# Order of work between the passes of a two-layer encoder trunk: conversions, bias table, reciprocal roots, norms, pooled products and last rows

**Trace summary.** How to read it: one execution, slowest core, us unless ns; L and a number is a source line. 1 busy time by engine, 2 the same in 40 slices (tenths; PEclk the granted TensorE clock), 3 DMA queues, 4 the chain that set the end, 5 groups by cost and what they waited for, 6 DMA issues and landing times.

```text
span 3379.2 us, 56676 instructions; the slowest of 8 cores (3356.7 to 3379.2 us)
## 1 busy us (share of the span) xinstructions
PE 3270.8 (97%) x18000; PEld 1458.6 (43%) x18000; DVE 2031.9 (60%) x3244; ACT 1508.9 (45%) x2322; POOL 1208.8 (36%) x965
## 2 busy tenths in 40 slices
PE   7999989989999999998999999998999999999998
PEld 3444434434444444443444444433444444444443
DVE  4666654637547556463567666767475575674665
ACT  4767643414224234242777777773242232332321
POOL 5555523415234334240000000001364463562655
PEclk9999999999999999999999999999999999999999
DMA  9799898788697797594244444446553553553552
GB/s 169 166 177 206 183 220 245 211 215 222 188 232 214 196 234 222 168 238 179 107 155 170 171 153 146 150 163 215 205 206 128 190 215 119 190 205 129 192 179 91
DMA packets 109071, 622.18 MB, mean 184 GB/s; under 512 B 12432, under 2 KB 16784, under 8 KB 60304
## 3 DMA queue, kind: packets, MB, share of 16 engines
q1 hardware_dynamic: 101616, 551.27, 48.3%
q0 software_dynamic: 7168, 67.29, 15.1%
HBM read 590.89 MB, written 144.18 MB: 218 GB/s over the span
## 4 chain that ended last, share of the span: by engine, by line
PE 86%; DMA 3%; ACT 2%; issue 2%; DVE 2%; SPq 2%; POOL 1%; DVEq 0%; ACTq 0%; POOLq 0%
PE psb L332 36%; PE psb L522 17%; PE psb L340 9%; PE psb L544 6%; PE psb L556 3%; PE psb L571 3%; DMA ring<-wc 2%; PE psb L683 2%; PE psb L446 2%; PE psb L500 2%; PE psb L669 1%; PE psb L353 1%; PE psb L641 1%; PE psb L646 1%; PE psb L675 1%
## 5 line engine op out<-in xcount | busy, mean ns | idle before, releaser
L332 PE MATMUL psb<-xb,ring 128*128 128x512 bf16 x6368 | 1400.6, 382 | 38.2 <-DMA ring<-wc 19.3
L332 PEld LDWEIGHTS psb<-xb,ring 128*128 128x128 bf16 x6368 | 623.2, 98 | 795.9 <-issue 65.9
L847 ACT ACTIVATE cb<-psb,zero,vec 128x512 f32<-128x512 f32 x352 | 273.4, 777 | 1131.7 <-PE psb L332 1130.7
L522 PE MATMUL psb<-ring,gbuf 128*128 128x512 bf16 x2640 | 574.4, 380 | 10.2 <-DMA ring<-wc 10.2
L1289 POOL TENSOR_TENSOR rs<-mv,epst 128x1 f32<-128x1 f32 x128 | 38.4, 300 | 1440.4 <-DVE mv L963 1440.4
L955 DVE TENSOR_TENSOR R<-R,psb 128x512 f32<-128x512 f32 x192 | 126.9, 680 | 486.5 <-PE psb L522 459.4
L522 PEld LDWEIGHTS psb<-ring,gbuf 128*128 128x128 bf16 x2640 | 258.6, 98 | 323.7 <-issue 13.9
L910 ACT ACTIVATE Pt<-psb,zero 128x1024 bf16<-128x1024 f32 (+3 forms) x312 | 328.9, 1076 | 98.3 <-PE psb L646 87.2
L1048 DVE SCALAR_TENSOR_TENSOR cb<-psb,vec,cb 128x511 f32<-128x511 f32 x352 | 263.8, 749 | 86.8 <-ACT gh L851 53.3
L1148 DVE TENSOR_TENSOR Pt<-Pt,Bt 128x1024 bf16<-128x1024 bf16 (+3 forms) x312 | 208.4, 669 | 153.0 <-ACT Pt L910 151.4
L839 ACT ACTIVATE ge<-cb,vec 128x512 f32<-128x512 f32 x352 | 253.0, 719 | 93.3 <-DVE cb L1051 92.8
(11 more groups left out here) (129 smaller groups left out, 3537.6 us busy)
## 6 DMA issues: line engine op xcount, KB each, us to landing
ring<-wc SPq DMA_DIRECT2D x304, 1024.0 KB, 6.7
res<-R SPq DMA_DIRECT2D x96, 512.0 KB, 4.9
R<-res SPq DMA_DIRECT2D x96, 512.0 KB, 6.6
wc<-wsrc POOLq DMA_DIRECT2D x46, 1024.0 KB, 15.5
xt<-xts SPq DMA_DIRECT2D x24, 1024.0 KB, 25.2
xb<-xt SPq DMA_DIRECT2D x24, 1024.0 KB, 10.4
ring<-wc SPq DMA_DIRECT2D x32, 768.0 KB, 14.4
R<-xN SPq DMA_DIRECT2D x32, 512.0 KB, 9.5
```

Of the source, the lines that this page charges most:

```text
L332: i = pe.matmul(ps[b], lhsT=w[:, kc * 512 + col:kc * 512 + col + 128], rhs=src[:, kc, :], start=kc == 0, stop=kc == 7)
L522: i = pe.matmul(ps[bs[tb]], lhsT=gbuf[:, j, tb * 128:tb * 128 + 128], rhs=slot(L)[:, j8 * 512:j8 * 512 + 512], start=j == 0, stop=j == NFF ...
L847: act.activation(out=cb[j % 3][:, :], in_=ps[b], func=AF.Identity, bias=zero[:, :], scale=vcol(dw, 2 * NFF + j)).then_inc(*c_act.up((s, t, ...
```

**Starting point.**

- time, median of 3: 3473.02 us (3387.22 to 3591.71)
- profiled execution: 3380.71 us, span of its slowest core 3379.2 us
- TensorE (PE): 3270.8 us busy, 97%
- VectorE (DVE) / ScalarE (ACT) / GpSimd (POOL): 60% / 45% / 36% busy
- PE idle, 60 to 432 us (seven tiles of pass A): 1.5 to 1.9 us in each 53 us
- PE idle, 475 to 520 us (pass B's first tile): 19.3 us, granted clock 0.79, DMA share 0.95
- PE idle, 620 to 725 us (B's second tile): 9.8 us
- PE idle, 1540 to 1620 us (B to C): 10.1 us
- PE idle, 2270 to 2360 us (C to D): 12.2 us, granted clock 0.94
- PE idle, 3325 to 3380 us (end): 11.7 us

**Computes.**

```python
# layer 0: mixer of pooled groups and a conformer convolution
u = x @ w_in                          # 1024 -> 512 pooled | 512 value | 512 gate
d = trailing_mean(a, w) - a           # four groups, w = 2, 4, 8, 16
y_a = einsum('bsgc,gcd->bsgd', d, pool_w) * pool_scale
glu = b_val * sigmoid(b_gate)
y_b = silu(layer_norm(causal_dwconv(glu, width 31)))
x = LN(alpha * x + concat([y_a, y_b]) @ w_out)
# layer 1: mixer of chunked attention, 16 heads of 64, band of 576 keys
pr = softmax(q k^T * scale + rel_bias); x = LN(alpha * x + (pr v) @ w_o)
# each layer, behind its mixer
gate, val = split(x @ w_up)           # 1024 -> 2 * 2816
ffn = (gelu(causal_dwconv(gate, width 3)) * val) @ w_down
ple = sigmoid(x @ w_gate + b) * (p @ w_proj)
x = LN(alpha * x + ffn + ple)
```

**Change tried.**

- One conversion more is issued in pass A, at three per tile and none in the last tile; the three that are left of the first twenty are each tied to a product of pass B's first tile.
- In pass A the pooled products go in front of the convolution (from the second tile on), and GpSimd forms all four pooled groups before the reciprocal roots of the tile before.
- The loads of three ring blocks go ahead of the gate's weights; the bias table is loaded in two halves in the sixth and seventh tile of pass B instead of in the second.
- VectorE's norms at the start of pass C stand behind unit 3 instead of unit 0; the roots of pass C's last tile go ahead of the scales of pass D.
- The last 128 rows are finished in two fused steps instead of three, and stored in halves.

```diff
--- before.py
+++ after.py
@@ -298,7 +298,7 @@
         to_convert = (list(range(W_B, W_B + DN)) + [W_B + WG, W_B + WG + 1, NBLK] + list(range(W_B + DN, W_B + WG))
                       + list(range(W_K, W_D + DN)) + [W_D + WG, W_D + WG + 1, NBLK + 1] + list(range(W_D + DN, W_D + WG)))
         conv_index = {blk: i for i, blk in enumerate(to_convert)}
-        EARLY = 16
+        EARLY = 17
 
         def converted(blk):
             i = conv_index[blk]
@@ -723,10 +723,13 @@
                 else:
                     for j in range(4):
                         replicate(t, j)
+                if t:
+                    pool_proj(t)
                 conv(t)
                 if t:
                     turn_all("A", t - 1, R6)
-                pool_proj(t)
+                else:
+                    pool_proj(t)
                 cstats(t, 3)
             for t in range(NT):
                 ffn("B", t)
@@ -784,6 +787,13 @@
                 act.wait_ge(*cn_dve.at((t, j, "mul")))
                 act.activation(out=ycat[:, 4 + j, :], in_=hbuf[:, j, :], func=AF.Silu, bias=vcol("conv_ln_b", j),
                                scale=vcol("conv_ln_g", j)).then_inc(*ycat_act.up((t, j)))
+
+            def take_pool(t):
+                for g in range(4):
+                    b, n = B.of(("pw", t, g))
+                    act.wait_ge(B.full[b], n + 1)
+                    act.activation(out=ycat[:, g, :], in_=ps[b], func=AF.Identity, bias=zero[:, :],
+                                   scale=vcol("pool_scale", g)).then_inc(B.free[b], 1)
 
             def mixer0(t):
                 if t:
@@ -810,6 +820,8 @@
                         if t and j == 0 and q == 0:
                             act.wait_ge(*glu4_dve.at(t - 1))
                         act.activation(out=glu4[:, j, q, 28:540], in_=ps[b], func=AF.Identity, bias=zero[:, :]).then_inc(B.free[b], 1)
+                if t:
+                    take_pool(t)
                 for j in range(4):
                     b, n = B.of(("cv", t, j))
                     act.wait_ge(B.full[b], n + 1)
@@ -821,11 +833,8 @@
                                    bias=vcol("conv_dw_b", j)).then_inc(*zb_act.up((t, j, 1)))
                 if t:
                     turned_all("A", t - 1)
-                for g in range(4):
-                    b, n = B.of(("pw", t, g))
-                    act.wait_ge(B.full[b], n + 1)
-                    act.activation(out=ycat[:, g, :], in_=ps[b], func=AF.Identity, bias=zero[:, :],
-                                   scale=vcol("pool_scale", g)).then_inc(B.free[b], 1)
+                if t == 0:
+                    take_pool(t)
 
 
             def ffn(s, t):
@@ -1149,7 +1158,7 @@
                                           in1=Bt[:, 2 * p:2 * p + 2, c0 + q0:c0 + 512], op=ALU.mult).then_inc(*pb_dve.up(n))
                         if i == 0 and t > 1 and p < 2:
                             z_norm("C", t - 2, p + 2)
-                        if i == 0 and t == 0 and p < 2:
+                        if i == 3 and t == 0 and p < 2:
                             z_norm("B", NT - 1, 2 * p)
                             z_norm("B", NT - 1, 2 * p + 1)
                         if i == 3 and t and 1 <= p < 5:
@@ -1210,14 +1219,16 @@
             def finish_block(tb):
 
                 t = NT - 1
+                dve.wait_ge(*bn_dve.at(("D", t, tb, "v")))
+                dve.wait_ge(*fin_land.at("gb"))
+                dve.scalar_tensor_tensor(out=R[tb][:, :], in0=R[tb][:, :], scalar=mv[tb][:, 0:1], in1=gfin[:, :], op0=ALU.subtract,
+                                         op1=ALU.mult).then_inc(*fin_dve.up((tb, "g")))
+                dve.wait_ge(*fin_dve.at((tb, "g")))
                 dve.wait_ge(*rs_pool.at(("D", t, tb)))
-                dve.tensor_scalar(out=R[tb][:, :], in0=R[tb][:, :], scalar1=mv[tb][:, 0:1], scalar2=rs[tb][:, :],
-                                  op0=ALU.subtract, op1=ALU.mult).then_inc(*fin_dve.up((tb, "n")))
-                dve.wait_ge(*fin_land.at("gb"))
-                dve.wait_ge(*fin_dve.at((tb, "n")))
-                dve.tensor_tensor(out=R[tb][:, :], in0=R[tb][:, :], in1=gfin[:, :], op=ALU.mult).then_inc(*fin_dve.up((tb, "g")))
-                dve.wait_ge(*fin_dve.at((tb, "g")))
-                dve.tensor_tensor(out=R[tb][:, :], in0=R[tb][:, :], in1=bfin[:, :], op=ALU.add).then_inc(*fin_dve.up((tb, "b")))
+                for h in range(2):
+                    cols = slice(h * 512, h * 512 + 512)
+                    dve.scalar_tensor_tensor(out=R[tb][:, cols], in0=R[tb][:, cols], scalar=rs[tb][:, :], in1=bfin[:, cols], op0=ALU.mult,
+                                             op1=ALU.add).then_inc(*fin_dve.up((tb, "b", h)))
 
             finish_block(3)
 
@@ -1303,12 +1314,10 @@
                     pool.wait_ge(*zh_pool.at((s, t, tb, "g")))
                     pool.tensor_tensor(out=R[tb][:, :], in0=R[tb][:, :], in1=bfin[:, :], op=ALU.add).then_inc(*zh_pool.up((s, t, tb, "b")))
 
-            def normalise(s, t, more=()):
+            def normalise(s, t):
                 rstd(s, t, 0)
                 for tb in range(1, 4):
                     rstd(s, t, tb)
-                    if tb <= len(more):
-                        convert(more[tb - 1], more[tb - 1] + 1)
                     if not rows_by_dve(s, t):
                         zhat(s, t, tb - 1)
                 if not rows_by_dve(s, t):
@@ -1353,14 +1362,15 @@
                 lo = (EARLY if t == 0 else 20 + 28 * (t - 1) // (NT - 1)) if s == "B" else 0
                 hi = 20 + 28 * t // (NT - 1) if s == "B" else 0
                 cut = [lo + (hi - lo) * k // 4 for k in range(5)]
-                convert(cut[0], cut[1])
                 if t:
+                    convert(cut[0], cut[1])
                     normalise(s, t - 1)
                     convert(cut[1], cut[2])
                 elif s == "B":
-                    normalise("A", NT - 1, range(cut[1], cut[4]))
-                else:
-                    normalise("C", NT - 1)
+                    normalise("A", NT - 1)
+                    for i in range(lo, hi):
+                        pool.wait_ge(*B.filled((s, t, "v", 9 + 4 * (i - lo))))
+                        convert(i, i + 1)
                 for tb in range(4):
                     residual(s, t, tb)
                 if t:
@@ -1397,12 +1407,11 @@
                 if t and t + 1 < NT:
                     load_xb(t + 1)
                 if t:
-                    convert(EARLY * (t - 1) // (NT - 1), EARLY * t // (NT - 1))
-                for g in range(3):
+                    convert(min(EARLY, 3 * (t - 1) * 7 // (NT - 1)), min(EARLY, 3 * t * 7 // (NT - 1)))
+                for g in range(4):
                     pool_mix(t, g)
                 if t:
                     normalise("A", t - 1)
-                pool_mix(t, 3)
             residual_scale("B")
             pool.wait_ge(*bt_exp.at(9))
             load_pb("B", 0)
@@ -1414,6 +1423,7 @@
             for t in range(1, NT):
                 for tb in range(4):
                     rstd("C", t - 1, tb)
+            normalise("C", NT - 1)
             residual_scale("D")
             pool.wait_ge(*B.filled(("pd", NT - 1, 7)))
             load_pb("D", 0)
@@ -1459,8 +1469,14 @@
                     *xt_back.up(nxb(s, t), 16))
 
             def store_r(s, t, tb):
+                if s == "D" and t == NT - 1 and tb == 3:
+                    for h in range(2):
+                        cols = slice(h * 512, h * 512 + 512)
+                        sp.wait_ge(*fin_dve.at((tb, "b", h)))
+                        sp.dma_start(out=out[tok(t, tb), cols], in_=R[tb][:, cols]).then_inc(*out_land[tb].up((t, h), 16))
+                    return
                 if s == "D":
-                    sp.wait_ge(*(fin_dve.at((tb, "b")) if t == NT - 1 and tb == 3 else zh_pool.at((s, t, tb, "b"))))
+                    sp.wait_ge(*zh_pool.at((s, t, tb, "b")))
                     sp.dma_start(out=out[tok(t, tb), :], in_=R[tb][:, :]).then_inc(*out_land[tb].up(t, 16))
                     return
                 sp.wait_ge(*(zh_dve if rows_by_dve(s, t) else zh_pool).at((s, t, tb)))
@@ -1535,9 +1551,9 @@
                     sp.wait_ge(*mix_pool.at((NT - 1, 3, "d")))
                     sp.wait_ge(*bt_back[0].at(8))
                     sp.wait_ge(*bt_back[1].at(9))
-                    load_gate("B")
                     for i in range(7, 10):
                         ring_load(W_B + UP + i)
+                    load_gate("B")
                     for tb in range(4):
                         store_r("A", NT - 1, tb)
                     for tb in range(4):
@@ -1565,10 +1581,10 @@
                     else:
                         load_xb("C", 0)
                     ring_load(W_B + UP + 10)
-                    if t == 1:
-                        for h in range(2):
-                            src = btx.rearrange("p (g n) -> p g n", g=16)
```

(7 more changed lines are left out.)

**Predicted.** TensorE was taken to bound the kernel, busy 3271 of 3379 us. From 3381 us, -48 between the passes and +32 in pass A summed to 3365; it predicted 3368 us, range 3322 to 3425.

**Outcome.** Change in run time: +0.81%.

The kernel became 0.8% slower: 3415.72 us (median of 4 runs, 3413.79 to 3417.44), ratio to the kernel before 1.0081 with a 95% interval of 1.0057 to 1.0105. The median of before is higher (3431.09 us), since some of its runs were disturbed by a slower state that the chip has for any kernel; the ratio compares undisturbed runs of both. The profiled execution took 3413.79 us beside 3380.71 us before. Core 1 is the slowest core of before (span 3379.2 us) and within half a microsecond of the slowest of after (3411.7 us), so it is read in both.

The account below looks back on a forecast made before the run.

Parts of the forecast that it names:

- gains between the passes: From pass B's first tile to the last rows: waits and low-clock stretches go, together -48 us.
- loss in pass A: Pass A: first root later, VectorE's evictions late, 4 to 5 us lost per tile net, +32 over seven tiles.
- pass B's first tile: First feed-forward tile: about 18 of 19.3 us of waits vanish, and some 4 where the granted clock fell to 0.79.
- The mechanism: Pass A: fourth pooling group delays first root to near 96, VectorE's eviction follows, TensorE's block 3 starts near 98 or later.
- the pooled products scaled early: Pass A, each tile's end: scaling the pooled products early takes 2.7 us off ScalarE's chain.
- Splitting the bias table's load over two later tiles: Pass B: loading the bias table in two later tiles saves about 8 of 10.2 us.
- Norms of the last pass-B tile behind unit 3: Start of pass C: kT evicted 3.2 us sooner twice, winning 5 of 8.4 us.
- Roots ahead of the scales of pass D: Last pass: roots no longer behind a 13 us load; of 6.7 and 3.4 us waits and clock 0.94, about 11.
- Last rows in two fused steps and stored in halves: Kernel's end: one operation fewer in the chain and stores in halves win 2.5 us.
- The way to slower: VectorE's delay grows to 9 us per tile (+63), saturated DMA gives back only half (-28): 3416 us.

**Why the prediction was wrong.**

It said: slightly faster (3368 us), because gains between the passes (-48 us) outweigh a loss in pass A (+32 us). It came out 0.8% slower: pass A lost 48.5 us in seven tiles, and all that stands behind pass A won only 18.0. Between the forecast span and the measured one lie some 49 us; 27 of them are pass B's first tile and 16.5 the seven tiles of pass A.

**The main cause** of the slower kernel is GpSimd's order in pass A. Its fourth pooled group, 8 us long, runs ahead of the reciprocal roots of the tile before. In the second tile the first root is ready at 96.8 us instead of 87.0, and 7.9 us of that are the order's, since the tile itself begins 1.9 us later. VectorE stands at the first norm with the evictions of the output projection behind it, and TensorE waits for a bank in each of seven tiles, 39.3 us together where there was no such wait. With nothing but this order put into the kernel before, the kernel took 1.011 of its time (1.007 to 1.015), and the seven tiles 417.9 us instead of 371.3. With the whole change they took 419.8 us.

**The mechanism was foreseen, its size was not.** The prediction traced root, norm, eviction and bank, and placed the first root near 96 us and the last block near 98 or later; they came at 96.8 and 99.4, 1.9 us of both from the later start of the tile. It put the loss at 4 to 5 us per tile, and it was 6.9 (48.5 in seven). The gain that it counted against it, the pooled products scaled early, did come: TensorE's waits for the turned rows, 6.9 and 2.7 us in the seven tiles before, are gone, while they stayed (6.8 and 2.6 us) with only GpSimd's order changed. Two terms were missing from the sum:
- The granted clock. After the stalls of 2.4 to 8.8 us the next sixteen matmuls of 512 columns run partly at 1.2 GHz: 5.0 to 5.9 us instead of 3.6, with a mean granted clock of 0.67 after the stall of 3.44 us and of 0.60 after that of 8.80. Over the seven tiles the same matmuls were busy 371.5 us instead of 359.6, so 11.9 of the 48.5 us are clock. The Trainium skill, page "TensorE: Matmul & The Clock Gate", section "Part 1: The HAM clock gate", names these two levels, 1.2 GHz when idle and 2.4 GHz when busy; the trace agrees, with 0.50 from 580 to 590 us, where no matmul ran, and 1.00 from 610 us on.
- The rows. VectorE's norms also release the stores of the residual rows, and the loads of the next rows follow these in SyncE's queue. A late root moved the first load from 105.0 to 110.7 us, to the other side of GpSimd's conversions (issued from 111.1 us before, from 108.8 us after). The loads then landed in 27.3 us instead of 8.7, and VectorE waited 37.6 us for rows in four tiles. The Trainium skill, page "DMA: Bandwidth & Descriptors", section "Issuing engines are not separate DMA queues", says that transfers started by sync and gpsimd run on the same 16 engines and interleave; the longer landing times agree with it. It is no second cause: with GpSimd's order alone put into the kernel before, VectorE waited for rows in only two tiles (11.7 us) and TensorE still in all seven, and with the conversions moved to the middle of GpSimd's pooled groups, the rows landed in 7.7 us, VectorE waited for the roots in all seven tiles instead (50.4 us), and the tiles took 426.0 us.

**The step that failed outright** was pass B's first tile: -22 us forecast, +4.8 measured. The prediction took it that of TensorE's 19.3 us of waiting for ring blocks about 18 vanish, once three conversions are spread and the ring's loads go ahead of the gate's. The waits were for blocks 5, 6 and 7 (TensorE's rows, before):

```profile
485.71 9.44 PE L332 MATMUL psb<-xb,ring 128*128 128x512 bf16 x32 [4.80 <-DMA ring<-wc]
503.81 8.94 PE L332 MATMUL psb<-xb,ring 128*128 128x512 bf16 x32 [8.65 <-DMA ring<-wc]
...
519.04 9.84 PE L332 MATMUL psb<-xb,ring 128*128 128x512 bf16 x32 [5.85 <-DMA ring<-wc]
```

Two things were overlooked. The first is that the swap cannot issue these blocks sooner. Blocks 4 to 6 were issued ahead of the gate's weights already. Block 7 may be loaded only when TensorE has finished block 3; SyncE stands at that wait with all that is behind it, and issued the block at 474.14 us, as soon as the wait was over. Before, the gate's weights were issued at 457.67 us, during the wait; after, they came behind it.

The second is block 10. In SyncE's queue it stands behind the loads of the next rows, and these wait until the stores of rows have landed: before, the first store was issued at 475.90 us, the row loads at 526.40 and block 10 at 530.20. TensorE, held up at blocks 5 to 7, needed it only at 543.88. Once those waits are gone TensorE comes earlier and waits there. With pooled part, even conversions and gate order put back, which leaves the spread conversions, the waits for blocks 5 to 7 were gone and one of 15.4 us stood at block 10. SyncE's rows before and then after (start us, us, instruction):

```profile
457.67 1.28 SPq L1489 DMA_DIRECT2D wg<-wc  x2
...
475.90 30.43 SPq L1467 DMA_DIRECT2D res<-R  x4
```

```profile
526.31 2.31 SPq L1505 DMA_DIRECT2D wg<-wc  x2
...
530.08 2.65 SPq L1483 DMA_DIRECT2D res<-R  x4
581.18 4.88 SPq L1494 DMA_DIRECT2D R<-res  x4
```

After, the DMA engines idle just ahead of that and are nearly full behind it (stretch, its length, busy us of PE, PEld, DVE, ACT, POOL, granted clock, DMA share, GB/s):

```profile
510.00:520.00 10.00, 10.00 (x48) 4.57 (x47) 9.04 (x16) 0.22 (x1) 2.72 (x5) 1.00 0.01 2
...
570.00:580.00 10.00, 0.00 (x0) 0.00 (x0) 0.91 (x2) 0.00 (x0) 0.00 (x0) 0.54 0.86 157
```

The stores of rows that follow the gate's loads land up to 53.5 us after their issue (up to 50.4 before), the next rows' loads wait for them, and block 10 of the ring stands behind those loads, issued at 586.22 us: TensorE is through with block 9 at 568.0 and waits 28.8 us. With only the gate's loads put back in front, the DMA share in the 10 us from 510 us was 0.89 instead of 0.01, the wait 14.2 us and the tile 127.8 us instead of 141.9. So some 14 us are the swap's.

The rest of the forecast gain depended on what pass A did. Behind a fast pass A (pooled part, even conversions and gate order put back) the tile took 127.4 us where the kernel before took 137.1: the spread of its conversions, with one conversion more in pass A, won 9.7 us. But with nothing but GpSimd's order changed in the kernel before, conversions not spread and the gate in front, the tile took 125.4 us, with one wait for the ring of 11.9 us, at block 7. Behind a slow pass A the tile is thus 11.7 us shorter without any change of its own, and spreading the conversions wins nothing more (127.8 us). Why the tile is shorter there, no run takes apart.

**The other steps:**
- Splitting the bias table's load over two later tiles: -8 forecast, -12.5 measured; all 10.2 us of waiting are gone, and the down projection no longer runs at a lower clock after them (before, 112 of its matmuls took 26.34 us behind the wait of 7.2 us, 0.235 us each instead of 0.217).
- Norms of the last pass-B tile behind unit 3: -5 forecast. From the last down projection of pass B to the last unit of pass C it is 753.6 us instead of 761.9, -8.3; the waits for kT fell from 8.4 to 2.6 us, and no run parts the other 2.5 us.
- Roots ahead of the scales of pass D: -11 forecast, -3.2 measured (the rest of that stretch). The 10.1 us of waits that hung on the roots are gone, but the stores of rows are now ready while the loads of scales, gate and last norms (issued from 2360 to 2367 us) are under way. They land in 29.3 us (median), and the ring's later blocks come late: 7.63 and 3.17 us of new waits. With pooled part, even conversions and gate order put back such waits were still there, 9.7 and 1.7 us.

```profile
2396.73 8.86 PE L332 MATMUL psb<-xb,ring 128*128 128x512 bf16 x32 [7.63 <-DMA ring<-wc]
...
2416.55 8.75 PE L332 MATMUL psb<-xb,ring 128*128 128x512 bf16 x32 [3.17 <-DMA ring<-wc]
```

- Last rows in two fused steps and stored in halves: -2.5 forecast, +1.2 measured. From TensorE's end (3368.29 and 3399.59) to VectorE's last result it is 7.5 us before and 7.0 after, and from there to the end of the span 3.4 and 5.1 us. The fused first step takes 2.24 us, and the root's first addition on GpSimd, 0.19 us before, takes 1.17 and ends with it (3404.03 and 3403.99). Why the last stretch, behind VectorE's end, is 1.7 us longer with the store in halves is not shown. Lines of VectorE, GpSimd and VectorE, after:

```profile
3401.75 2.24 DVE L1224 SCALAR_TENSOR_TENSOR R<-R,mv,gfin 128x1024 f32<-128x1024 f32 x1 [0.18 <-DVE mv L972]
```

```profile
3402.86 1.17 POOL L1300 TENSOR_TENSOR rs<-mv,epst 128x1 f32<-128x1 f32 x1
```

```profile
3405.21 1.41 DVE L1230 SCALAR_TENSOR_TENSOR R<-R,rs,bfin 128x512 f32<-128x512 f32 x2 [1.23 <-POOL rs L1302]
```

**The way to slower** that the prediction named, VectorE's delay grown to 9 us per tile and half the gains lost to the DMA engines, gave 3416 us, and 3415.7 was measured. That the two agree is luck: its two terms, +63 and -28 (half of -48 is -24), were +48.5 and -18.0 (4.8 - 12.5 - 11.5 + 1.2), and the two errors largely cancel. In kind it held, a larger delay per tile and gains lost to the order of transfers. The prediction gave it no chance of its own: a time 1% above the one before lies in "within 2%", which had 0.78 and does not say on which side. Its centre was on the wrong side because the loss per tile was worked out from one pass through the chain, without what a stall does to the clock and to the transfers that hang on it, and the gain in pass B's first tile from the waits alone, without what TensorE meets when they are gone.

Open are the 1.9 us of pass A's first tile, less than the cores differ among themselves (57.5 to 61.3 us before), and why a longer pass A shortens pass B's first tile.

**What to carry to other kernels.**

Before you move a block of work ahead of a short instruction on a helper engine, ask who waits for the short one: here roots of 0.6 us held evictions, and 8 us ahead of them cost 46.6 us in seven tiles, more than all gains between the passes. Price a stall of a busy TensorE with its clock, here a third more than the idle time (11.9 on 36.7 us), and follow what the late engine releases, stores and the loads behind them too. In an in-order issue queue, a load that can go now should not be put behind a wait for a consumer: moving 3 MB behind such a wait left the DMA engines idle for 10 us, and with this alone undone TensorE's next wait for the ring fell from 28.8 to 14.2 us. And before you count a wait as won, ask what the engine meets when it comes earlier: here waits of 19.3 us for blocks 5 to 7 went, and one of 15.4 us for block 10 came, whose load hangs on stores of rows.

**What the runs showed of the hardware.**

- A few microseconds of idling can be enough for the clock: after waits of 3.44 and 8.80 us the same sixteen matmuls took 5.30 and 5.93 us instead of 3.6, and in the 10 us without a matmul at 570 us the granted clock read 0.54. It is not so each time: with only GpSimd's order changed, sixteen matmuls behind a wait of 3.06 us took 3.61 us.
- GpSimd's small instruction beside a VectorE instruction with two SBUF inputs: 1.17 us instead of 0.19, ending within 0.04 us of the other; on all eight cores it took 1.17 or 1.18. The VectorE instruction is slow too, 2.24 us, and in its first 1.16 us GpSimd still ran an addition of 128x1024; in the kernel before, a VectorE step of this size with two SBUF inputs and no GpSimd work beside it took 1.23. The Trainium skill, page "SBUF — State Buffer", section "SBUF: two separate sides", says that the two engines share a port pair, and that a VectorE instruction with two SBUF inputs and a GpSimd instruction that reads SBUF exclude each other, the one that starts first holding the pair to its end; these rows agree, and no run here tries it alone. By it, fusing two VectorE steps into one with a second SBUF input can delay the very root that the next step waits for.
- Moving where a transfer is issued on GpSimd is not free to GpSimd: three conversions took it 1.7 us in its queue.
